# Low-rank gate products as one fp32r pass over stacked rows, with the gate and attention chains placed earlier

### What is the reference?

```python
xn = rmsnorm(x, norm1_g)
q, k, v, r, a_lr, cb, cc, ch, cu, cv = split(xn @ w_in)       # a_lr has 16 columns (GLA_RANK)
loga = log_sigmoid(a_lr @ w_a2 + b_a) / GLA_TAU               # 512 columns
b = cumsum(loga, axis=3); g = b[:, :, :, -1]
qt = q * exp(b); kt = k * exp(-b); kd = k * exp(g - b)
A = where(mask, einsum('bhncd,bhnsd->bhncs', qt, kt), 0.0)
o = einsum('bhncs,bhnse->bhnce', A, v) + einsum('bhncd,bhnde->bhnce', qt, S_prev)
h = x + concat[gla(o, r), conv(cb, cc, ch), chunk_mlp(cu, cv)] @ w_out
y = h + (silu(rmsnorm(h) @ w_gate) * (rmsnorm(h) @ w_up)) @ w_down
```

### Which lines change?

The low-rank result is split into a high and a low part, and so is `w_a2`; both are stacked over 96 rows (high, low and high against high, high and low), so that one fp32r pass over 96 rows does what an fp32 product over 32 rows did. ScalarE writes the high rows, VectorE the low ones. The table `w_a2` comes in 96 rows, and has a place of its own. VectorE makes -|z| with one operation behind the biased gates, in place of ScalarE's absolute value. The gate products, the exponentials, the logarithms and the VectorE passes are put up to three chunks earlier. The four keys of the last state are copied in one operation without their scale, and the attention rows are no longer scaled on their own: the scale is applied where they are split into `atk_h` and `atk_l`, now tile by tile. Attention and the products with x start one chunk earlier, and the masks of the chunk mixer are made later. The diff, cut:

```diff
-AX_FIRST = FIRST["ch"] + 5
+AX_FIRST = FIRST["ch"] + 4
...
-        alr = sb("alr", [2 * RANK, TA])
+        alr = sb("alr", [6 * RANK, TA], F32R)
...
+        wa_hl = over(0, "wa_hl", [6 * RANK, 512])
...
+        wa2 = over(0, "wa2", [6 * RANK, 512], F32)
...
-        b_a, wa2 = ex[:, 1, :], ccb[0:2 * RANK]
+        b_a = ex[:, 1, :]
...
-            g.dma_start(wa2, t["w_a2"]).then_inc(load["wa2"], 16)
+            g.dma_start(wa2[:], t["w_a2"]).then_inc(load["wa2"], 16)
...
             def low_rank_gate(i):
...
-                    pe.wait_ge(s["alr_out"], 1)
-                    pe.wait_ge(load["wa2"], 16)
+                    pe.wait_ge(s["alr_out"], 2)
+                    pe.wait_ge(s["wal_lo"], 2)
...
-                    pe.matmul(bank[:, :], alr[:, i * P:(i + 1) * P], wa2, start=True, stop=True).then_inc(s["ms_done"], 1)
+                    pe.matmul(bank[:, :], alr[:, i * P:(i + 1) * P], wa_hl[:], start=True, stop=True).then_inc(s["ms_done"], 1)
...
-                    pe.matmul(bank[C:TW, :], alr[:, TP:TA], wa2, start=True, stop=True).then_inc(s["ms_done"], 1)
+                    pe.matmul(bank[0:TW, :], alr[:, TP - C:TA], wa_hl[:], start=True, stop=True).then_inc(s["ms_done"], 1)
...
             def a_times_x(k):
...
-                    pe.wait_ge(s["atk_lo"], 2)
+                    pe.wait_ge(s["atk_lo"], NT)
...
-                FIRST["cv"] + 4: [lambda: low_rank_gate(2), lambda: low_rank_gate(3)],
-                FIRST["cv"] + 6: [lambda: low_rank_gate(4)],
+                FIRST["cv"] + 2: [lambda: low_rank_gate(2), lambda: low_rank_gate(3)],
+                FIRST["cv"] + 3: [lambda: low_rank_gate(4)],
...
             def gates_out():
...
-                    nc.scalar.copy(alr[:, a * HALF:(a + 1) * HALF], banks[6 + a][0:2 * RANK, 0:HALF]).then_inc(s["alr_done"], 1)
...
-                    act.wait_ge(s["alr_done"], a + 1)
-                    act.nop().then_inc(ms_free[a], 1)
-                act.nop().then_inc(s["alr_out"], 1)
+                    for r in (0, 4 * RANK):
+                        nc.scalar.copy(alr[r:r + 2 * RANK, a * HALF:(a + 1) * HALF], banks[6 + a][0:2 * RANK, 0:HALF])\
+                            .then_inc(s["alr_done"], 1)
...
+            def gate_weights_hi():
+                act.wait_ge(load["wa2"], 16)
+                nc.scalar.copy(wa_hl[:], wa2[:]).then_inc(s["wal_hi"], 1)
...
-                run(lt[rows, tiles, :], loga[rows, tiles, :], ACT.Abs).then_inc(s["z_terms"], 1)
-                act.wait_ge(s["z_terms"], 2 * n + 1)
-                run(lt[rows, tiles, :], lt[rows, tiles, :], ACT.Exp, scale=-1.0).then_inc(s["z_terms"], 1)
+                run(lt[rows, tiles, :], lt[rows, tiles, :], ACT.Exp).then_inc(s["z_terms"], 1)
             def log_sigmoid_ln(n):
...
-                act.wait_ge(s["z_terms"], 2 * n + 2)
+                act.wait_ge(s["z_terms"], n + 1)
...
             def atk_hi(j):
...
-                act.wait_ge(s["kw_done"], 2 * j + 2)
+                act.wait_ge(s["kw_done"], 1)
...
-                nc.scalar.copy(atk_h[:, 2 * j:2 * j + 2, :], atk[:, 2 * j:2 * j + 2, :]).then_inc(s["atk_hi"], 1)
+                for i in (2 * j, 2 * j + 1):
+                    run(atk_h[:, i, :], atk[:, i, :], ACT.Copy, scale=RS2_TOK[:, i:i + 1]).then_inc(s["atk_hi"], 1)
...
-                    act.wait_ge(s["kw_done"], NT)
+                    act.wait_ge(s["kw_done"], 1)
...
-                for i in range(NT):
-                    run(atk[:, i, 256:320], bank[:, i * C:(i + 1) * C], ACT.Copy, scale=RS2_TOK[:, i:i + 1])\
-                        .then_inc(s["kw_done"], 1)
-                after_read("kw_done", NT, free)
+                run(atk[:, :, 256:320], bank[:, 0:NT * C].rearrange("p (i c) -> p i c", i=NT), ACT.Copy).then_inc(s["kw_done"], 1)
+                after_read("kw_done", 1, free)
...
-            at(FIRST["cv"] + 5, log_sigmoid_exp, 0)
-            at(FIRST["cv"] + 7, log_sigmoid_exp, 1)
-            at(FIRST["q"], log_sigmoid_exp, 2)
-            for n, c in enumerate((0, 1, 1)):
-                at(FIRST["q"] + c, log_sigmoid_ln, n)
-            at(FIRST["q"] + 2, loga_hi, 0)
-            at(FIRST["q"] + 3, loga_hi, 1)
+            at(11, gate_weights_hi)
+            at(FIRST["cv"] + 4, log_sigmoid_exp, 0)
+            at(FIRST["cv"] + 6, log_sigmoid_exp, 1)
+            at(FIRST["cv"] + 7, log_sigmoid_exp, 2)
+            at(FIRST["cv"] + 7, log_sigmoid_ln, 0)
+            at(FIRST["q"], log_sigmoid_ln, 1)
+            at(FIRST["q"], log_sigmoid_ln, 2)
+            at(FIRST["q"] + 1, loga_hi, 0)
+            at(FIRST["q"] + 2, loga_hi, 1)
...
-                at((FIRST["ch"], FIRST["ch"] + 1, FIRST["ch"] + 2, FIRST["ch"] + 5)[k] if k < XT else AX_FIRST + k, x_tile_hi, k)
-            at(FIRST["ch"] + 4, atk_hi, 0)
-            at(FIRST["ch"] + 4, atk_hi, 1)
+                at((FIRST["ch"], FIRST["ch"] + 1, FIRST["ch"] + 2, FIRST["ch"] + 4)[k] if k < XT else AX_FIRST + k, x_tile_hi, k)
+            at(FIRST["ch"] + 2, atk_hi, 0)
+            at(FIRST["ch"] + 3, atk_hi, 1)
...
             def atk_lo(j):
-                dve.wait_ge(s["atk_hi"], j + 1)
-                both = slice(2 * j, 2 * j + 2)
-                v.tensor_tensor(atk_l[:, both, :], atk[:, both, :], f32(atk_h[:, both, :]), ALU.subtract).then_inc(s["atk_lo"], 1)
+                for i in (2 * j, 2 * j + 1):
+                    dve.wait_ge(s["atk_hi"], i + 1)
+                    v.scalar_tensor_tensor(out=atk_l[:, i, :], in0=atk[:, i, :], scalar=RS2_TOK[:, i:i + 1], in1=f32(atk_h[:, i, :]),
+                                           op0=ALU.mult, op1=ALU.subtract).then_inc(s["atk_lo"], 1)
...
+            def gate_weights_lo():
...
+                dve.wait_ge(s["wal_hi"], 2)
+                rows = slice(4 * RANK, 6 * RANK)
+                v.tensor_tensor(wa_hl[rows], wa2[rows], f32(wa_hl[rows]), ALU.subtract).then_inc(s["wal_lo"], 1)
...
+            def gates_lo():
...
+                for a in range(2):
+                    cols = slice(a * HALF, (a + 1) * HALF)
+                    dve.wait_ge(s["alr_done"], 2 * a + 2)
+                    v.tensor_tensor(alr[2 * RANK:4 * RANK, cols], banks[6 + a][0:2 * RANK, 0:HALF],
+                                    f32(alr[0:2 * RANK, cols]), ALU.subtract).then_inc(s["alr_out"], 1)
+                    dve.wait_ge(s["alr_out"], a + 1)
+                    dve.nop().then_inc(ms_free[a], 1)
...
-                    dve.nop().then_inc(s["z_pre"], 1)
+                    rows, tiles = LOGA_PARTS[i // 2]
+                    v.scalar_tensor_tensor(out=lt[rows, tiles, :], in0=loga[rows, tiles, :], scalar=-1.0,
+                                           in1=loga[rows, tiles, :], op0=ALU.mult, op1=ALU.min).then_inc(s["z_pre"], 1)
...
-                    chain(v.copy_predicated(a, mA[:, i, :].unsqueeze(1).to_broadcast([P, HEADS, C]),
-                                            bank[:, (i % 2) * 256:(i % 2 + 1) * 256].rearrange("p (h t) -> p h t", h=HEADS)))
-                    v.tensor_scalar(atk[:, i, 0:256], atk[:, i, 0:256], RS2_TOK[:, i:i + 1], None, ALU.mult)\
+                    v.copy_predicated(a, mA[:, i, :].unsqueeze(1).to_broadcast([P, HEADS, C]),
+                                      bank[:, (i % 2) * 256:(i % 2 + 1) * 256].rearrange("p (h t) -> p h t", h=HEADS))\
...
-                dve.nop().then_inc(free, 1)
+                after_read("at_done", 2 * j + 2, free)
...
-            for i, c in enumerate((4, 4, 6, 6, 8)):
+            at(11, gate_weights_lo)
+            at(11, gates_lo)
+            for i, c in enumerate((3, 3, 4, 4, 5)):
...
-            at(FIRST["cv"] + 5, cm_masks)
-            at(FIRST["q"] + 1, gate_log, 0)
+            at(FIRST["v0"] + 2, cm_masks)
+            at(FIRST["q"], gate_log, 0)
...
-                at((FIRST["ch"], FIRST["ch"] + 1, FIRST["ch"] + 2, FIRST["ch"] + 5)[k] if k < XT else AX_FIRST + k, x_tile_lo, k)
-            at(FIRST["ch"] + 3, attention, 0)
-            at(FIRST["ch"] + 3, attention, 1)
-            at(FIRST["ch"] + 4, atk_lo, 0)
-            at(FIRST["ch"] + 4, atk_lo, 1)
+                at((FIRST["ch"], FIRST["ch"] + 1, FIRST["ch"] + 2, FIRST["ch"] + 4)[k] if k < XT else AX_FIRST + k, x_tile_lo, k)
+            at(FIRST["ch"] + 1, attention, 0)
+            at(FIRST["ch"] + 2, attention, 1)
+            at(FIRST["ch"] + 3, atk_lo, 0)
+            at(FIRST["ch"] + 3, atk_lo, 1)
...
-            "w_a2": np.concatenate([a["w_a2"][0][:, dk]] * 2), "b_a": a["b_a"][0][dk],
+            "w_a2": np.concatenate([a["w_a2"][0][:, dk]] * 6), "b_a": a["b_a"][0][dk],
```

### What did one profiled run look like?

The page is one execution under the profiler, slowest core; times in us unless marked ns, Lnnn a source line. Parts: engine busy times, 40 slices in busy tenths (PEclk is TensorE's granted clock), DMA queues, the critical chain, the costliest instruction groups (busy, mean ns, idle before and its releaser), DMA issues.

```text
span 703.8 us, 9006 instructions; the slowest of 8 cores (698.1 to 703.8 us)
## 1 busy us (share of the span) xinstructions
PE 667.6 (95%) x3298; PEld 431.6 (61%) x3298; DVE 555.4 (79%) x610; ACT 503.9 (72%) x615; POOL 32.4 (5%) x43
## 2 busy tenths in 40 slices
PE   4999979999999999999999999999899999899995
PEld 4997547688798455655566665665455555454552
DVE  5533677987798599989899998997777787877784
ACT  5567587877766888898777777876666766666664
POOL 0132700000000000000000000000000000000000
PEclk9999999999999999999999999999999999999999
DMA  8997469999899999999999999999999999999971
GB/s 262 316 315 200 134 194 285 297 297 278 272 321 322 328 333 313 322 313 318 333 342 345 341 332 332 344 343 343 332 335 343 338 343 338 339 337 342 339 277 35
DMA packets 39652, 214.14 MB, mean 304 GB/s; under 512 B 4927, under 2 KB 4948, under 8 KB 22254
## 3 DMA queue, kind: packets, MB, share of 16 engines
q1 hardware_dynamic: 37600, 206.11, 88.8%
q0 software_dynamic: 1856, 7.40, 3.7%
q10 hardware_dynamic: 152, 0.06, 0.0%
HBM read 212.39 MB, written 1.16 MB: 303 GB/s over the span
## 4 chain that ended last, share of the span: by engine, by line
PE 48%; DMA 29%; DVE 13%; ACT 7%; issue 3%; ACTq 0%; SPq 0%; DVEq 0%
DMA raw_room<-w_down_in 18%; PE bank L444 15%; PE bank L445 15%; PE bank L446 15%; DMA raw<-w_gu_in 10%; DVE w_lo L1531 9%; ACT w_hi L1096 4%; DMA raw<-w_in_in 1%; ACT L729 1%; PE bank L495 1%; ACT log_terms L729 1%; PE bank L496 1%; DVE early L1225 0%; PE bank L452 0%; PE bank L453 0%
## 5 line engine op out<-in xcount | busy, mean ns | idle before, releaser
L1531 DVE TENSOR_TENSOR w_lo<-raw,w_hi 128x1024 fp32r<-128x1024 f32 x109 | 132.1, 1230 | 56.6 <-ACT w_hi L1096 54.0
L1096 ACT CAST w_hi<-raw 128x1024 fp32r<-128x1024 f32 x109 | 111.9, 1047 | 53.0 <-PE bank L446 20.4
L444 PE MATMUL bank<-w_hi,hn 128*68 128x512 f32 x352 | 139.7, 397 | 5.0 <-DVE w_lo L1531 4.2
L445 PE MATMUL bank<-w_hi,hn 128*68 128x512 f32 x352 | 138.4, 393 | 0.0
L446 PE MATMUL bank<-w_lo,hn 128*68 128x512 f32 x352 | 138.2, 392 | 0.0
L1531 DVE TENSOR_TENSOR w_lo<-raw_room,w_hi 128x1024 fp32r<-128x1024 f32 x82 | 98.5, 1222 | 20.1 <-ACT w_hi L1096 17.9
L1096 ACT CAST w_hi<-raw_room 128x1024 fp32r<-128x1024 f32 x82 | 84.5, 1050 | 35.7 <-PE bank L446 16.2
L1531 DVE TENSOR_TENSOR w_lo<-early,w_hi 128x1024 fp32r<-128x1024 f32 x74 | 88.9, 1222 | 15.1 <-ACT w_hi L1096 12.6
L1531 DVE TENSOR_TENSOR w_lo<-raw_late,w_hi 128x1024 fp32r<-128x1024 f32 x71 | 84.9, 1222 | 14.0 <-ACT w_hi L1096 11.9
L1096 ACT CAST w_hi<-early 128x1024 fp32r<-128x1024 f32 x74 | 76.1, 1048 | 27.2 <-PE bank L446 13.6
L1096 ACT CAST w_hi<-raw_late 128x1024 fp32r<-128x1024 f32 x71 | 73.0, 1050 | 25.6 <-DMA raw_late<-w_down_in 9.8
(11 more groups left out here) (247 smaller groups left out, 1004.6 us busy)
## 6 DMA issues: line engine op xcount, KB each, us to landing
raw<-w_in_in SPq DMA_DIRECT2D x48, 512.0 KB, 6.7
raw_late<-w_gu_in SPq DMA_DIRECT2D x21, 1024.0 KB, 14.2
raw_room<-w_gu_in SPq DMA_DIRECT2D x21, 1024.0 KB, 14.7
early<-w_gu_in SPq DMA_DIRECT2D x19, 1024.0 KB, 14.5
raw<-w_gu_in SPq DMA_DIRECT2D x18, 1024.0 KB, 16.3
early<-w_down_in SPq DMA_DIRECT2D x10, 1024.0 KB, 24.8
raw<-w_down_in SPq DMA_DIRECT2D x10, 1024.0 KB, 24.6
raw_late<-w_down_in SPq DMA_DIRECT2D x10, 1024.0 KB, 24.5
```

Of the source, the lines that this page charges most:

```text
L444: pe.matmul(out, op_h, mv_h, start=first, stop=False)
L445: pe.matmul(out, op_l, mv_h, start=False, stop=False)
L1096: nc.scalar.copy(w_hi[:, c % RING, :, :].rearrange("p k f -> p (k f)"), w[:, 0:CK * W])\
L1531: v.tensor_tensor(w_lo[:, c % RING, :, :].rearrange("p k f -> p (k f)"), w[:, 0:CK * W], f32(w_hi[:, c % RING, :, :].rearrange("p k f -> p ...
```

### What were the times without the change?

| | us |
|---|---|
| time, median of 3 runs | 711.26 (709.77 to 711.53) |
| the profiled execution's own time | 705.96 |
| its span on the slowest core (core 5) | 703.8 |
| PE busy | 667.6 (95%) |
| VectorE busy | 555.4 (79%) |
| ScalarE busy | 503.9 (72%) |
| DMA, mean over the span | 304 GB/s of 214.14 MB |

### What happened to the run time?

Faster: a run takes 0.59% less time than it did.

The change took 706.52 us, the median of 4 runs (706.14 to 707.35), against 711.26 us before. The ratio of the means is 0.9941, with a 95% interval of 0.9920 to 0.9961, so the gain is 2.8 to 5.7 us. In a second comparison on another chip, with 9 runs of the change and 18 of the kernel before, it took 708.07 against 711.12 us: ratio 0.9956 (0.9943 to 0.9970), 2.1 to 4.1 us. The forecast was 707.2. On the chip of the first four experiments some pairs of cores ran at a granted clock of about 0.95 in nearly every execution, so for those four kernels the text gives, in place of the time, the median span of the cores above 0.985 (called the cores at full clock).

A forecast was written before the change was run, and what follows sets the result against it. TensorE and the in-order ScalarE and VectorE were taken to bound the gate stage, transfers the end. 3.6 + 2.5 - 2 + 0.5 = 4.6 us local gain, 4 arriving, gave 707.2 us, range 702.8 to 711.6.

The forecast's parts named there:

- The gate stage is bounded by TensorE and by what ScalarE and VectorE, which split the weights, let through in their order: Gate stage: TensorE and the in-order ScalarE and VectorE set its pace, not transfers, whose share is 0.41 from 80 to 95 us.
- The moved chain gives back 2.5 us of waiting: Around the logarithms: the chain, moved up and spread over three chunks, returns some 2.5 of 3.8 us of TensorE idle time.
- The products save 3.6 us of TensorE, less 2 us of waiting for the split: 1.6 net: Five gate products fall from about 4.8 to 1.2 us; the first waits about 2 us for VectorE's three small subtractions.
- VectorE has room for -|z|, which stands in the sum at nothing: Gate stage: VectorE gains about 3.1 us of -|z|, ScalarE loses its absolute values; VectorE has room, so no cost is counted.
- The attention part (its scale applied later, attention a chunk sooner) gives 0.5 us: Attention rows and their products with x: counted as 0.5 us of the net local gain.
- Most of the saving, 4 of 4.6 us, reaches the end: From gate stage to kernel end, which transfers bound: of 4.6 us net local gain, 4 arrive.
- The way that was named: Gate stage: a shorter stage frees chunk slots sooner and fills idle DMA time there, so most of the saving reaches the end.

The follow-up runs named there:

- the first four experiments: The changed kernel with, in turn: low-rank product run twice, fp32 products, old positions, old attention part; full-clock spans 703.7, 696.7, 701.0, 697.85 us, against 701.0 before.

### Why was the prediction right, and which of its terms was not?

The prediction was 707.2 us; measured were 706.52 on one chip (ratio 0.9941, interval 0.9920 to 0.9961) and 708.07 against 711.12 on another (0.9956, interval 0.9943 to 0.9970).

The main cause of the gain is that the gate chain was put up to three chunks earlier. With the new positions alone, and the old fp32 products, absolute values and attention rows, the kernel took 708.76 us against 711.12 (ratio 0.9964, interval 0.9952 to 0.9977), beside 708.07 for the whole change. With only the positions put back in the changed kernel, TensorE came to the gate block with a lead of 0.2 us over the kernel before in place of 3.57 (the lead is what TensorE needs less from the first chunk of cv to that of the gate block), and the span of the cores whose granted clock was above 0.985 had a median of 701.0 us, as in the kernel before. The masks of the chunk mixer moved with the chain in both of these kernels and were not moved by themselves. Their old place is not where the gain arises: before, they took 1.23 us of VectorE from 75.0 us on core 1, and VectorE then still waited 1.17 us for ScalarE; with the new positions alone the lead is -0.03 us at the first chunk of q, by when the masks were long done, and 3.70 at the third.

- **The gate stage is bounded by TensorE and by what ScalarE and VectorE, which split the weights, let through in their order.** The second half held, the first did not. Before, TensorE waited 4.5 us for weight chunks around the logarithms, because VectorE did its three log passes in one run ahead of a chunk, with the two gate splits close behind it. Moved up, these passes begin 5.1 us earlier (87.5 in place of 92.6) and are spread between the chunks. TensorE itself had room. On three of the eight cores in the first trace of the change its clock fell to half (1.2 of 2.4 GHz) behind the wait for the split (granted clock 0.76 from 70 to 77 us, where the other five show 1.00), and it ended the second chunk of cv 1.2 to 1.5 us later than on the other five; at the second chunk of q all eight were level again (25.98 to 26.02 us behind the first chunk of cv).
- **The moved chain gives back 2.5 us of waiting.** Right. The positions alone took TensorE's idle time from 60 to 110 us down from 4.47 to 1.48 us, 2.99 less.
- **The products save 3.6 us of TensorE, less 2 us of waiting for the split: 1.6 net.** This step failed. Both prices were right: with the fp32 products put back TensorE was busy for 49.17 us of that stretch in place of 45.61, 3.56 more, and the wait for the split was 1.8. But the net was zero: the lead of the kernel with fp32 products was 3.56 us, that of the change 3.57. What was missed is that TensorE did not bound the stage once the chain was moved. The wait for weight chunks rose from 0.8 to 2.1 us with the short products, and one of 0.6 for a bank came up. A saving on an engine that then waits for another is idle time, not a gain; I had added a saving on TensorE to a saving of its waits, as though both could be had in full.
- **VectorE has room for -|z|, which stands in the sum at nothing.** The term was worth about 0.7 us. The kernel with the new positions alone and the change with the fp32 products put back differ, up to the block ch, only in who makes -|z| and in where the table `w_a2` lies; at the first chunk of cc the one leads by 3.48 us and the other by 4.14. VectorE's room was not large there: it went from 8.04 to 13.19 busy us of 15 between 80 and 95, and two of the three operations stand on the chain of waits right ahead of a weight split. Where the positions are the old ones, the rest of the change makes TensorE wait longer (7.3 us in place of 4.5). -|z| was not moved by itself.
- **The attention part (its scale applied later, attention a chunk sooner) gives 0.5 us.** Too large: with it put back alone the lead was 3.38 us in place of 3.57. It gains 0.6 through the blocks ch to cu, but in v0, where the masks of the mixer had been moved, the change loses 0.9, the change without the attention part 0.4, and the change with the gate chain and the masks in their old places less than 0.1. What the masks' new place costs was not counted in the sum.
- **Most of the saving, 4 of 4.6 us, reaches the end.** Right in kind. The lead was smaller than forecast (3.57 at the gate block) and the time fell by 3.1 to 4.2, by the two ratios. The way that was named fits: transfers used idle time sooner, at a share of 0.65 in place of 0.41 from 80 to 95 us, and by 450 us the cores had on average 135.43 MB in place of 134.35; these 1.08 MB, 0.13 of them for the wider table, take 3.2 us at the 338 GB/s of the late stage. The second trace of the change had 135.12 MB by then and the positions alone 134.66, so such counts show the direction and not the size. How far the end passes on a lead can't be read from one pair of profiles, in which it had shrunk to 0.2 us at the last chunk; the timed runs decide that.

So the number came out partly by luck. The products were too large in the sum by 1.6 us and the attention part by 0.3; against that the positions gave 0.3 more than was counted, and -|z| 0.7 where nothing was counted. That leaves 3.7 of the 4.6 us, beside a measured lead of 3.57; of this 3.1 to 4.2 arrived, no smaller share than the 4 of 4.6 assumed.

That the short products save what they do agrees with the Trainium skill, "FP8 and Floating Point Precision", section "TensorE Precision Notes": true fp32 goes through the array four times. Here one product took 0.955 us in fp32 (1.91 for two) and 0.23 as one pass of the same columns, 4.2 times.

### What carries over to other kernels?

Before adding the saving on one engine to the saving of its waits, ask which engine bounds the stage once the waits are gone: only one of the two may count. Where engines run in order and also feed the main stream, moving a side chain by some chunks, so that its passes lie between the feeds and not in one run, can be worth more than making its parts cheaper, and costs no instruction. Test such a change by undoing its parts one at a time, and read idle time and lead together: a part that changes busy time by 3.6 us and the lead by nothing is not on the path.

### What was not expected of the hardware?

The same longest wait of 2.6 us in the kernel before was followed by a fall of TensorE's granted clock to half (1.2 of 2.4 GHz) on four of the eight cores and not on the others: core 5 shows 0.89 on average from 95 to 110 us, core 1 shows 1.00 from 60 to 110 with the same wait. In the change core 3 shows 0.91 from 60 to 80, after the wait for the split, where core 5 shows 1.00 after the same 1.8 us. So whether the clock falls behind a short wait differs from core to core in one execution. In these two traces the fall cost next to nothing by the gate block: the stretch from the first chunk of cv to that of the gate block was 234.28 to 234.32 us on all eight cores before and 230.65 to 230.80 in the change. In the second trace of the change core 4's clock fell later (0.76 from 205 to 212 us), and there the stretch was 231.94 us against 230.66 to 230.78 on the others.

One execution can also differ from the others of its kernel by more than the effect: the kernel before took 705.96 us in its first profiled execution, and 709.77 to 711.53 in the three timed runs behind its median; on the second chip 18 runs took 709.01 to 713.64.
